# Value tiles of the first two sequence quarters projected during the key and query pass

## Chip, cores and metric

One Trainium2 chip, all 8 of its cores, one batch element on each; the cores exchange nothing. The time is that of the slowest core, in device microseconds, and the figure for a kernel is the median of its runs. The kernel before takes 2154.31 us (3 runs, 2153.89 to 2156.17).

## The reference

Two layers, each on x of 2048 x 1024 per core:

```python
h = adaln(rms_norm(x, g_mix), sh1, sc1)
q_a, k_a, v_a, q_b, k_b, v_b, gate_a, gate_b = jnp.split(h @ w_in, IN_OFFSETS, axis=-1)
q_a, k_a, q_b, k_b = ...             # per head of 64: rms_norm, then rope
y_a = swa_attention(q_a, k_a, v_a, sinks) @ w_o_swa     # window 128, 8 query heads, 2 key/value heads
y_b = moba_attention(q_b, k_b, v_b) @ w_o_moba          # 8 heads, own block of 256 and top 3 past blocks
mixed = jax.nn.sigmoid(gate_a) * y_a + jax.nn.sigmoid(gate_b) * y_b
x = x + gt1[:, None, :] * (mixed @ w_out)
h = adaln(rms_norm(x, g_mlp), sh2, sc2)
x = x + gt2[:, None, :] * (jnp.square(jax.nn.relu(h @ w_up)) @ w_down)
```

The shifts, scales and gates (sh1 to gt2) are `silu(c) @ w_ada + b_ada`, six vectors of 1024 per layer. The values v_a and v_b have 2 x 64 and 8 x 64 columns.

## The kernel before

The sequence is cut into four quarters s = 0 to 3 of 512 tokens. `make_plan` writes one list of items; every engine walks that same list in order and executes what of each item is its own. So the order of the list is the order of each engine's queue, and semaphores do the rest. A PSUM bank is handed out by `Ring` objects: whoever takes a bank waits for the event that let it go.

Key and query pass, one per layer. 52 tiles (13 per quarter: four of `kb`, four of `qa`, four of `qb`, one of `ka`) are pipelined over ticks t = 0 to 54. In tick t TensorE does, in this order: for tile t-3 a rotation matmul (`qk3`, line 883), the first four of eight projection matmuls of tile t (`qk1`, line 873), for tile t-1 the sum of squares (`qk2`, line 879), and the other four of tile t. ScalarE squares (line 1080) and takes the reciprocal root (line 1086). VectorE does three 128 x 512 operations per tile: normalize (line 1222), times sine (line 1231), add (line 1234); for each of the four `kb` tiles of a quarter it also reduces the finished key tile (line 1242, and after the fourth line 1251). GpSimd multiplies by the cosine (line 1425). `qk1` of tile t needs the bank that line 1222 frees of tile t-3. In layer 0 the same ticks carry the norms of quarters 1 to 3 (squares on ScalarE line 1054, small operations on GpSimd lines 1406 and 1409, scaling on GpSimd line 1415, transposes on TensorE line 860, evictions on ScalarE line 1073) and the stream of adaLN columns (`ada`: a load of w_ada into a ring of three slots, GpSimd line 1390; 16 narrow matmuls, line 847). Layer 1 has only the norm of quarter 3 there, from tick 12.

Value tiles (`v_tile`): four of 128 tokens x 512 columns per quarter (line 893, eight matmuls of 512 columns) and one of 4 x 128 tokens x 128 columns (line 898, 32 matmuls of 128 columns). The five of quarter 0 run in ticks 46, 48, 50, 52 and 54 and ScalarE copies them out (lines 1093, 1095). The other fifteen are the filler of the first attention stage: `v_fill` gives TensorE one tile at a time between the score groups of quarter 0, and VectorE copies them out (lines 1259, 1261). GpSimd writes the column of ones beside the values once per layer (`ones`, line 1374) in tick 46.

First attention stage (quarter 0): 12 groups, four for the sliding window and eight for MoBA. A group is: scores (lines 911, 925), filler, transposes of the last finished head pair (line 957), and the probabilities times values of the group before (line 947). The exponential is ScalarE's (line 1103), masks (1271, 1275) and normalization (1284 to 1297) are VectorE's. There is one accumulator, banks 4 and 5: the first step of a head pair waits until VectorE has normalized the pair before. The filler loop hands out tiles while their cost sum is below total * (group + 1) / 12; a tile counts 8, the total is 120, so groups get 2, 1, 1, 1, 2, 1, 1, 1, 2, 1, 1, 1 tiles. The first group of the next quarter's attention has no filler.

DMA queues: weights and w_ada go through GpSimd's, x, the cosine/sine table (`cs_load`, line 1463) and the gates' store (line 1469, 1024 values of 4 bytes) through SyncE's. The table of quarter s may be loaded once quarter s-2 is done; in layer 0 SyncE reaches `cs_load` of quarter 2 only after the gates' store. The value weights `vb` (1 MB) are loaded in tick 20 of layer 0, and during the MLP before in layer 1.

## Time and profile before

| | us |
|---|---|
| median of 3 runs | 2154.31 |
| the profiled execution's own time | 2150.06 |
| its span on the slowest core (core 0) | 2148.3 |
| TensorE busy on that core | 1957.6 (91%) |
| VectorE, ScalarE, GpSimd busy | 1035.3, 845.5, 688.1 |
| layer 0: key and query pass, first attention stage (core 0) | about 60 to 258, 258 to 302 |
| layer 1: the same | about 1137 to 1279, 1279 to 1323 |

All positions are microseconds from the start of the span. A row of a timeline gives start, duration, engine, line, operation, and in brackets the idle time before it with what ended it. TensorE's matmuls overlap their neighbours, so the time a matmul costs is the distance from its start to the next one's.

### The profile page before, as it was taken

Reading aid. Unit: us, or ns where it says so; the run is one execution under the profiler, and the core shown is the slowest. Engines: PE = TensorE matmul, PEld = TensorE weight load, DVE = VectorE, ACT = ScalarE, POOL = GpSimd, SP = SyncE. Lnnn points to the kernel's source line nnn. Section 1 sums busy time; section 2 is a strip of 40 time slices with the busy share of each in tenths; the row PEclk is TensorE's granted clock in tenths of the full one; section 3 lists DMA queues with packets and bytes.
Section 4 is the critical chain, followed back from the end, with each engine's and each line's share of the span. In section 5 each row is a group of like instructions: output and inputs, shape, how many; then the busy total and the mean of one; then the engine's idle time right before and its main releaser. Section 6 shows DMA issues by size and latency. Waiting matters only on the chain.

```text
span 2148.3 us, 42139 instructions; the slowest of 8 cores (2133.7 to 2148.3 us)
## 1 busy us (share of the span) xinstructions
PE 1957.6 (91%) x12902; PEld 946.2 (44%) x13132; DVE 1035.3 (48%) x1870; ACT 845.5 (39%) x1277; POOL 688.1 (32%) x657
## 2 busy tenths in 40 slices
PE   1787898999999999999999898899999999999997
PEld 1233454444444444444443345444544444444443
DVE  2466765433255334343557876543325543333433
ACT  2555445566644111111245654556664411111110
POOL 1566300101024444444445540010102433334334
PEclk9898999999999999999999999999999999999999
DMA  9674650110034534434662035011003331313112
GB/s 174 178 91 76 89 102 4 38 40 2 2 79 109 89 58 77 64 68 76 109 123 67 24 53 106 2 41 40 2 2 79 89 59 20 60 20 58 22 69 89
DMA packets 40434, 136.94 MB, mean 64 GB/s; under 512 B 8356, under 2 KB 8484, under 8 KB 33060
## 3 DMA queue, kind: packets, MB, share of 16 engines
q0 software_dynamic: 21936, 85.11, 24.2%
q1 hardware_dynamic: 18292, 49.13, 7.3%
q8 instruction: 124, 2.03, 0.4%
q14 instruction: 82, 0.67, 0.1%
HBM read 202.00 MB, written 17.32 MB: 102 GB/s over the span
## 4 chain that ended last, share of the span: by engine, by line
PE 79%; issue 6%; DVE 5%; DMA 5%; POOL 2%; ACT 2%; DVEq 0%; another core or an unknown queue 0%; POOLq 0%; ACTq 0%; SPq 0%
PE PS L1016 20%; PE PS L1008 20%; PE PS L981 10%; PE PS L989 5%; PE PS L998 5%; PE PS L947 4%; PE PS L873 3%; PE PS L925 3%; PE PS L921 2%; PE PS L893 2%; DMA SB<-w_kvq 2%; DMA SB<-cs 2%; PE PS L860 1%; DVE SB L1234 1%; DVE SB L1222 1%
## 5 line engine op out<-in xcount | busy, mean ns | idle before, releaser
L1433 POOL TENSOR_TENSOR SB<-SB 128x512 f32<-128x512 f32 x320 | 407.5, 1274 | 1088.1 <-DVE SB L1353 1087.9
L1016 PE MATMUL PS<-SB 128*128 128x512 bf16 x2004 | 478.2, 379 | 4.4 <-DVE SB L1359 1.8
L1008 PE MATMUL PS<-SB 128*128 128x512 bf16 x2001 | 476.4, 379 | 2.8
L1116 ACT ACTIVATE SB<-PS 128x512 f32<-128x512 f32 x256 | 152.7, 597 | 672.8 <-PE PS L1008 672.8
L1103 ACT ACTIVATE SB<-PS 128x1024 bf16<-128x1024 f32 (+3 forms) x382 | 329.4, 914 | 163.7 <-PE PS L925 106.6
L1359 DVE SCALAR_TENSOR_TENSOR SB<-PS,SB 128x512 bf16<-128x512 f32 x256 | 176.9, 691 | 408.9 <-ACT SB L1116 408.9
L1016 PEld LDWEIGHTS PS<-SB 128*128 128x128 bf16 x2048 | 199.8, 98 | 244.5 <-issue 4.7
L1353 DVE TENSOR_TENSOR SB<-PS,SB 128x512 f32<-128x512 f32 x320 | 220.7, 690 | 173.2 <-PE PS L1016 110.4
L1008 PEld LDWEIGHTS PS<-SB 128*128 128x128 bf16 x2048 | 196.3, 98 | 229.2 <-issue 0.2
L981 PE MATMUL PS<-SB 128*128 128x512 bf16 x1002 | 238.3, 379 | 11.3 <-DVE SB L1343 4.8
L873 PE MATMUL PS<-SB 128*128 128x512 bf16 x793 | 215.3, 394 | 19.1 <-DVE SB L1222 7.7
L1343 DVE SCALAR_TENSOR_TENSOR SB<-SB,PS 128x512 f32<-128x512 f32 x128 | 87.7, 685 | 262.7 <-PE PS L989 261.2
L981 PEld LDWEIGHTS PS<-SB 128*128 128x128 bf16 x1024 | 96.6, 98 | 132.6 <-issue 22.4
L1425 POOL TENSOR_TENSOR SB<-SB 128x512 f32<-128x512 bf16 x104 | 121.0, 1165 | 90.5 <-DVE SB L1222 85.1
L1109 ACT ACTIVATE SB<-PS 128x512 f32<-128x512 f32 x128 | 76.5, 597 | 177.1 <-PE PS L981 162.1
L989 PE MATMUL PS<-SB 128*128 128x512 bf16 x458 | 120.5, 380 | 8.3 <-issue 7.8
L947 PEld LDWEIGHTS PS<-SB 128*128 128x128 bf16 x2672 | 105.0, 97 | 49.0 <-issue 18.7
L873 PEld LDWEIGHTS PS<-SB 128*128 128x128 bf16 x808 | 78.6, 100 | 108.4 <-issue 35.8
L947 PE MATMUL PS<-SB 128*128 128x65 bf16 x2672 | 115.8, 193 | 10.2 <-DVE SB L1275 6.0
L998 PE MATMUL PS<-SB 128*128 128x512 bf16 x488 | 117.5, 391 | 6.2 <-DVE SB L1347 3.0
L1086 ACT ACTIVATE SB<-PS,SB 128x512 f32<-128x512 f32 x104 | 71.6, 689 | 113.6 <-PE PS L879 108.5
L925 PE MATMUL PS<-SB 64*128 64x512 bf16 (+3 forms) x640 | 103.9, 346 | 3.4 <-ACT SB L1103 2.5
(106 smaller groups left out, 1629.5 us busy)
## 6 DMA issues: line engine op xcount, KB each, us to landing
SB<-x SPq DMA_DIRECT2D x32, 512.0 KB, 6.9
SB<-w_up POOLq DMA_DIRECT2D x16, 1024.0 KB, 8.4
SB<-w_down POOLq DMA_DIRECT2D x16, 1024.0 KB, 8.4
SB<-w_ada POOLq DMA_DIRECT2D x24, 512.0 KB, 11.6
SB<-w_ada POOLq DMA_DIRECT2D x48, 256.0 KB, 4.3
SB<-w_kvq POOLq DMA_DIRECT2D x8, 1024.0 KB, 15.6
SB<-w_gate POOLq DMA_DIRECT2D x8, 1024.0 KB, 9.4
xsp<-SB SPq DMA_DIRECT2D x16, 512.0 KB, 3.4
```

The source lines that it names most:

```text
L873: ins = e.matmul(ps(it.t.b, 512), w[:, k, it.p * 128:it.p * 128 + 128], h[:, k], start=k == 0, stop=k == 7)
L925: ins = e.matmul(ps(b + hf, 512)[:, q0:512], kT[r, p, ks], A[r, 4 + p, q0:512], start=not s_['bias'], stop=True)
L947: ins = e.matmul(ps(4 + b, 260)[:, j * 65:(j + 1) * 65], p_[:, b, j * 128:(j + 1) * 128], V[:, c, hd], start=s_['first'] and j == 0, stop= ...
L981: ins = e.matmul(ps(it.t.b, 512), w[:, k, jc:jc + 128], h[:, k], start=k == 0, stop=k == 7)
L989: ins = e.matmul(ps(it.t.b, 512), w[:, k, it.j * 128:(it.j + 1) * 128], A[:, 4 * it.gi + k], start=k == 0, stop=k == 3)
L998: ins = e.matmul(ps(it.t.b, 512), m[:, k, it.tq * 128:(it.tq + 1) * 128], w[:, k], start=k == 0, stop=k == 7)
L1008: ins = e.matmul(ps(it.t.b, 512), w[:, k, fc:fc + 128], h[:, k], start=k == 0, stop=k == 7)
L1016: ins = e.matmul(ps(it.t.b, 512), u[:, f, it.tq * 128:(it.tq + 1) * 128], w[:, f], start=f == 0, stop=f == 7)
L1103: e.activation(out=Pb(s_['n'])[:, :, q0:512], in_=ps(s_['t'].b, 2, 512)[:, :, q0:512], func=AF.Exp, scale=SCALE).then_inc(sem['pexp'], 1)
L1353: e.tensor_tensor(out=yt(it.n), in0=ps(it.t.b, 512), in1=G[:, it.hf * 512:(it.hf + 1) * 512], op=ALU.mult).then_inc(sem['ytmp'], 1)
L1359: e.scalar_tensor_tensor(out=ub(it.ub)[:, it.f], in0=ps(it.t.b, 512), scalar=0.0, in1=sqb(it.n), op0=ALU.is_gt, op1=ALU.mult).then_inc(sem ...
L1433: e.tensor_tensor(out=xh, in0=xh, in1=yt(it.n), op=ALU.add).then_inc(sem['xadd'], 1)
```

## The change

Ten value tiles, those of quarters 0 and 1, now run in the ticks of the key and query pass and are copied out by ScalarE; ten are left as filler of the first attention stage (total 80, so groups get 1, 1, 1, 1, 1, 0, 1, 1, 1, 1, 1, 0 tiles). In layer 0 the ticks are 27, 29, 41, 46 to 51 and 53; in layer 1 every second one from 27 to 45. For that the w_ada ring of layer 0 moves out of the value buffer, the ones are written in two halves (ticks 22 or 26, and 46), and layer 0 loads `vb` in tick 12 in place of 20.

```diff
-ADA_RING = (KV + 20480, TR + 3296)
+ADA_RING = ((S0, S0 + 4096, S0 + 12288), (TR + 3296, TR + 5344))
+V_TICKS = ((27, 29, 41, 46, 47, 48, 49, 50, 51, 53), (27, 29, 31, 33, 35, 37, 39, 41, 43, 45))
...
-            sem = 'vd' if s else 'vd0'
+            sem = 'vd' if s > 1 else 'vd0'
...
-            if l == 0 and t in (2, 6, 20):
-                add('w_load', l=0, w={2: 'qb', 6: 'kva', 20: 'vb'}[t], free=('xnq', 1))
+            if l == 0 and t in (2, 6, 12):
+                add('w_load', l=0, w={2: 'qb', 6: 'kva', 12: 'vb'}[t], free=('xnq', 1))
...
+            if t == (26 if l else 22):
+                add('ones', half=0, free=state['mlp_last'] if l else None)
             if t == 46:
-                add('ones', free=state['xn_free'][1] if l else state['ada_last'])
+                add('ones', half=1, free=state['xn_free'][1])
...
-            if t in (46, 48, 50, 52, 54):
-                v_tile(l, 0, (t - 46) // 2, tr)
+            if t in V_TICKS[l]:
+                i = V_TICKS[l].index(t)
+                v_tile(l, i // 5, i % 5, tr)
...
-            for s in (1, 2, 3):
+            for s in (2, 3):
...
-                return v_fill(), 120
+                return v_fill(), 80
...
-                elif it.k == 'v' and it.s == 0:
+                elif it.k == 'v' and it.s < 2:
...
-                        e.copy(out=V[:, it.p, 0:8, 0:64], in_=ps(it.t.b, 8, 64)).then_inc(sem['vd0'], 1)
+                        e.copy(out=V[:, it.s * 4 + it.p, 0:8, 0:64], in_=ps(it.t.b, 8, 64)).then_inc(sem['vd0'], 1)
...
-                    e.memset(V[:, :, :, 64:65], 1.0).then_inc(sem['ones'], 1)
+                    e.memset(V[:, 8 * it.half:8 * it.half + 8, :, 64:65], 1.0).then_inc(sem['ones'], 1)
```

## Rows read from the trace of the kernel before

**Rows 1.** The view of all cores: span and mean granted TensorE clock.

```profile
core 0: 2148.3 us, clock 0.986
...
core 7: 2147.5 us, clock 0.984
```

**Rows 2.** Layer 1, ticks 27 to 45: busy PE, PEld, DVE, ACT, POOL; clock, DMA.

```profile
1207.00:1258.00 51.00, 47.82 (x208) 19.10 (x212) 46.27 (x74) 26.88 (x42) 24.90 (x23) 1.00 0.20 42
```

**Rows 3.** Timeline of VectorE, layer 1: tiles 26, 28, 29, 31, 32 and 51.

```profile
1209.35 0.74 DVE L1222 SCALAR_TENSOR_TENSOR SB<-PS,SB 128x512 bf16<-128x512 f32 x1
...
1214.51 0.74 DVE L1222 SCALAR_TENSOR_TENSOR SB<-PS,SB 128x512 bf16<-128x512 f32 x1
...
1217.42 0.74 DVE L1222 SCALAR_TENSOR_TENSOR SB<-PS,SB 128x512 bf16<-128x512 f32 x1
...
1223.82 0.75 DVE L1222 SCALAR_TENSOR_TENSOR SB<-PS,SB 128x512 bf16<-128x512 f32 x1
...
1225.96 0.74 DVE L1222 SCALAR_TENSOR_TENSOR SB<-PS,SB 128x512 bf16<-128x512 f32 x1
...
1273.97 0.75 DVE L1222 SCALAR_TENSOR_TENSOR SB<-PS,SB 128x512 bf16<-128x512 f32 x1
```

**Rows 4.** Timeline of TensorE, layer 1: a wait after `kb` tiles, value tiles, the end.

```profile
1221.78 1.02 PE L873 MATMUL PS<-SB 128*128 128x512 bf16 x4 [0.82 <-DVE SB L1222]
...
1255.36 1.89 PE L893 MATMUL PS<-SB 128*128 128x512 bf16 x8
...
1261.48 1.89 PE L893 MATMUL PS<-SB 128*128 128x512 bf16 x8
...
1267.60 1.89 PE L893 MATMUL PS<-SB 128*128 128x512 bf16 x7
...
1272.65 0.38 PE L879 MATMUL PS<-SB 128*128 128x512 bf16 x1 [0.78 <-ACT SB L1080]
1273.09 1.89 PE L893 MATMUL PS<-SB 128*128 128x512 bf16 x8
1274.82 0.59 PE L883 MATMUL PS<-SB 128*128 128x512 bf16 x2
...
1278.77 0.39 PE L911 MATMUL PS<-SB 64*128 64x512 bf16 x2 [1.38 <-DVE SB L1234]
```

**Rows 5.** Timelines, layer 0's first attention: scores of groups 5 to 7, a normalization.

```profile
276.85 0.34 PE L925 MATMUL PS<-SB 64*128 64x256 bf16 x4
...
279.93 0.57 PE L925 MATMUL PS<-SB 64*128 64x512 bf16 x4
...
282.61 0.34 PE L925 MATMUL PS<-SB 64*128 64x256 bf16 x4
...
277.88 0.69 DVE L1297 TENSOR_TENSOR SB<-PS,SB 128x512 bf16<-128x512 f32 x1 [0.17 <-DVE SB L1286]
```

**Rows 6.** Timelines, layer 0: table waits of core 0 and core 7, `ada` of tick 18.

```profile
172.07 0.70 DVE L1231 TENSOR_TENSOR PS<-PS,SB 128x512 f32<-128x512 f32 x1 [5.76 <-DMA SB<-cs]
...
176.39 1.87 PE L873 MATMUL PS<-SB 128*128 128x512 bf16 x4 [6.88 <-DVE SB L1222]
...
168.73 0.70 DVE L1231 TENSOR_TENSOR PS<-PS,SB 128x512 f32<-128x512 f32 x1 [1.64 <-DMA SB<-cs]
...
127.08 0.54 PE L847 MATMUL PS<-SB 128*128 128x1 bf16 x16
```

**Rows 7.** DMA issues at 135 and 142 us, then the gates' store issued at 133.0.

```profile
SB<-w_kvq POOLq DMA_DIRECT2D x1, 1024.0 KB, 23.1
...
SB<-w_ada POOLq DMA_DIRECT2D x1, 512.0 KB, 19.2
...
DMA to landing us min/median/max: 28.9/28.9/28.9
```

**Rows 8.** TensorE after a wait in layer 0, and the stretch behind it (columns as Rows 2).

```profile
206.28 1.28 PE L873 MATMUL PS<-SB 128*128 128x512 bf16 x4 [3.26 <-ACT SB L1073]
...
207.00:210.00 3.00, 2.78 (x23) 1.35 (x23) 0.75 (x1) 0.83 (x2) 0.00 (x0) 0.50 0.02 5
```

More of the change, by code:

```diff
@@ L933, in _ @@
                             if it.s == 0:
-                                e.wait_ge(sem['vd0'], 5 * (it.l + 1))
+                                e.wait_ge(sem['vd0'], 10 * it.l + 5)
                             else:
-                                e.wait_ge(sem['vd'], 15 * (it.l + 1))
-                            e.wait_ge(sem['ones'], it.l + 1)
+                                e.wait_ge(sem['vd0'], 10 * (it.l + 1))
+                                e.wait_ge(sem['vd'], 10 * (it.l + 1))
+                            e.wait_ge(sem['ones'], 2 * (it.l + 1))
                         if s_['m'] is not None:
@@ L1087, in _ @@
                                  bias=epsc).then_inc(sem['rsq'], 1)
-                elif it.k == 'v' and it.s == 0:
+                elif it.k == 'v' and it.s < 2:
                     got(e, it.t)
-                    if it.p == 0:
-                        e.wait_ge(sem['ones'], it.l + 1)
+                    if it.s == 0 and it.p == 0:
+                        e.wait_ge(sem['ones'], 2 * it.l + 1)
                     if it.p < 4:
-                        e.copy(out=V[:, it.p, 0:8, 0:64], in_=ps(it.t.b, 8, 64)).then_inc(sem['vd0'], 1)
+                        e.copy(out=V[:, it.s * 4 + it.p, 0:8, 0:64], in_=ps(it.t.b, 8, 64)).then_inc(sem['vd0'], 1)
                     else:
-                        e.copy(out=V[:, 0:4, 8:10, 0:64], in_=ps(it.t.b, 4, 2, 64)).then_inc(sem['vd0'], 1)
+                        e.copy(out=V[:, it.s * 4:it.s * 4 + 4, 8:10, 0:64], in_=ps(it.t.b, 4, 2, 64)).then_inc(sem['vd0'], 1)
                 elif it.k == 'att_qk':
@@ L1253, in _ @@
                     ins.then_inc(sem['km'], 1)
-                elif it.k == 'v' and it.s:
+                elif it.k == 'v' and it.s > 1:
                     got(e, it.t)
-                    if it.s == 1 and it.p == 0:
-                        e.wait_ge(sem['ones'], it.l + 1)
+                    if it.s == 2 and it.p == 0:
+                        e.wait_ge(sem['ones'], 2 * (it.l + 1))
                     if it.p < 4:
@@ L1372, in _ @@
                 elif it.k == 'ones':
-                    e.wait_ge(sem[it.free[0]], it.free[1])
-                    e.memset(V[:, :, :, 64:65], 1.0).then_inc(sem['ones'], 1)
+                    if it.free is not None:
+                        e.wait_ge(sem[it.free[0]], it.free[1])
+                    e.memset(V[:, 8 * it.half:8 * it.half + 8, :, 64:65], 1.0).then_inc(sem['ones'], 1)
                 elif it.k == 'first_ada_load':
@@ L1389, in _ @@
                     slot, wd = it.m % ADA_SLOTS[it.l], ADA_W[it.l]
-                    e.dma_start(out=bf(ADA_RING[it.l] + slot * wd * 2048, wd, 1024), in_=ada_d[it.l, it.c:it.c + wd].rearrange(
+                    e.dma_start(out=bf(ADA_RING[it.l][slot], wd, 1024), in_=ada_d[it.l, it.c:it.c + wd].rearrange(
                         'c p n -> p c n')).then_inc(sem['d_ada%d_%d' % (it.l, slot)], 16)
```

2 lines of the change are left out of this document (1 added, 1 removed).

## Prediction

> **What bounds the kernel now.** I began with the view of all cores: core 0 is the slowest at 2148.3 us and core 7 is 0.8 behind it [rows 1], so a gain that only core 0 gets is worth 0.8 us at most. Then the table of busy times: TensorE is busy 91% of the span, so the question is where the other 9% lies and whether a value tile can be put there. The sums by stretch of layer 1's ticks 27 to 45 show TensorE busy 47.8 and VectorE 46.3 of 51 us [rows 2]: two engines nearly even. VectorE's timeline says who leads. An ordinary tick lasts 2.14 us (1223.82 to 1225.96), one with a key reduction 2.91 (1214.51 to 1217.42) [rows 3]. TensorE's own pace shows where it leads: from the value tile at 1261.48 to the one at 1267.60 are 6.12 us for two ticks and one tile. A tile costs 1.73 (1273.09 to 1274.82), so a tick at TensorE's pace is 2.20 [rows 4]. So ordinary ticks have no hole to speak of; the holes are in the four ticks per quarter with a reduction (0.7 us each, 1.3 in the fourth), where TensorE waits for VectorE (0.82 at 1221.78) [rows 4]. The tile of tick 46, right behind such a block, disturbs nothing; those of ticks 48 and 50 lengthen VectorE's next tick by about 1.6 to 1.75. The tiles of ticks 52 and 54 lie in the drain, where TensorE would otherwise wait for the last rotations, and even so it waits 1.38 more [rows 4].
>
> In the first attention stage a group with one tile lasts 3.08 or 2.68 us (276.85, 279.93, 282.61) [rows 5] and TensorE's matmuls follow one another with gaps of 0.3: TensorE bounds it. There a tile taken away is worth its 1.73, unless the group then waits for something else.
>
> **The change, part by part.** TensorE's work stays the same; only its idle time can change.
>
> Attention stage, per layer. Five tiles go. Three go from groups that had two (0, 4, 8) and keep one: 3 x 1.73 = 5.2, and the gap of 0.3 before a second tile goes with them in at least two, 0.6. Group 5 keeps none. Its products wait for the one accumulator: the products before end where the group begins (276.85), the normalization then ends at 277.88 + 0.69 = 278.57, some 1.5 us after them with the transpose's hand-over [rows 5]. The scores cover 0.35 of that, so about 1.15 us of waiting appears and 1.73 - 1.15 = 0.6 is saved. Group 11 likewise, with a shorter MoBA normalization (1.2 in place of 1.5): 0.9 saved. Sum 7.3; bounds 5.2 (empty groups give nothing and no gap closes) and 8.65 (five full tiles). I take 7.1, nearer the sum of the groups.
>
> Layer 1, key and query pass. From VectorE's tile 26 (1209.35) to the first score matmul (1278.77) are 69.4 us [rows 3, 4]. After: 19 ticks carry ten tiles at TensorE's pace, because the tiles come every second tick and fill the reduction blocks only evenly (four ticks with two tiles: 4 x 2.20 + 3.46 = 12.3 for TensorE, about 3 x 2.91 + 3.5 = 12.2 for VectorE). That is 19 x 2.20 + 17.3 = 59.1. Six ticks without tiles: 13.2. The drain from tile 51 (1273.97) to the scores is 4.8 now; without the tile of tick 52 ahead of the rotation at 1274.82 VectorE starts 0.7 earlier: 4.1 [rows 3, 4]. Sum 76.4, so +7.0. Bounds: +4.1 if VectorE's lag swallows every tile in and next to a reduction block, +8.65 if none is swallowed. ScalarE takes 0.6 per tile for the copy and has more than 1 us free per tick; it hides it.
>
> Layer 0, key and query pass. Tiles 27 and 29 come ahead of TensorE's long wait for the cosine table of quarter 2 (6.88 us on core 0) [rows 6]; on core 7 VectorE waits 1.64 for the table and GpSimd's norm work stretches the next ticks, so the 3.46 us are covered there too. Tile 41 lies in a reduction block. Cost 0; if that cover were gone, 5.2. Ticks 46 to 51 get a tile each instead of three: +3 x 1.73 = 5.2, less the 0.78 us wait of tick 51, which the tile of tick 51 fills, less 0.7 in the drain [rows 4] (layer 0 repeats these rows); +3.7, and 0.5 because tile 41 uses slack that tile 46 uses now: +4.2.
>
> The load of `vb`, tick 12 for tick 20. It now shares the queues with the gates' store (28.9 us to landing), and lands after 23.1; w_ada behind it needs 19.2 [rows 7]. In the quiet stretch near 106 us it disturbs less, and the gates' store and then the table come sooner. On core 0 the 5.76 us wait of VectorE goes (part is already used by tiles 27 and 29): -5. On core 7 it is worth -0.9, since GpSimd comes right behind [rows 6]. Bounds 0 and the full waits. Of what is queued behind the moved load on GpSimd (cosine products, norm scaling, w_ada loads), the issue takes 0.6 us, hidden. The ones no longer wait for the last `ada`; nothing waited for them: 0. The Trainium skill, page "DMA: Bandwidth & Descriptors", section "Queues, rings and completion order", says a DMA engine takes turns between its queues packet by packet. By that rule the move helps the store and the table. The same page, section "Specifications", says pieces under 512 bytes are slow because they are read, modified and written; by that rule the store is slow by itself and the -0.9 and -5 shrink towards 0.
>
> Clock. Where TensorE stood 3.26 us before 206.28, the granted clock was 0.50 from 207 to 210 [rows 8], the lower level of 1.2 GHz, and matmuls there took twice as long: about 1.7 us lost. In layer 1 no tile is left in the drain: TensorE has four matmuls in 6.5 us. In layer 0 it stands some 3 us ahead of the scores. I put +1.7 in each layer (bounds 0 and 3.4), and 0.5 altogether for the waits of groups 5 and 11.
>
> Sum for core 7: layer 0 -7.1 + 4.2 - 0.9 + 1.7 = -2.1; layer 1 -7.1 + 7.0 + 1.7 = +1.6; plus 0.5: 0.0. Core 0: -4.1 more. So core 7 leads, at 2147.5 against 2148.3 of core 0 now: -0.8. The profiled execution took 2150.06, 1.8 over its span, and lies 4.25 below the median of the runs; carried to that median 2154.31 - 0.8 = **2153.5**.
>
> **The rivals.** Faster: the holes are filled as meant. The clock doesn't fall after the drains (-3.4), and attention gives back nearly all (8.2 in place of 7.1, -2.2), and the table stall, where the slowest core has it, goes. From -0.8 that is -6.4: 2148. For it: TensorE bounds the attention, and waits of 1.38 cost no clock now [rows 4]. Against: a drain with no tile is far longer than that.
>
> Slower, first: the empty and thin groups. With one tile a group, sliding-window groups are at the same time bound by VectorE (mask, copy, normalization about 3.4 us), so attention gives 5.2 per layer (+3.8), and the clock falls in both drains for twice as long (+3.4). -0.8 + 7.2 = +6.4: 2160.7. It decides once attention returns less than about 5.5 us per layer. Against: the VectorE copies of these tiles go too.
>
> Slower, second: the early `vb` load is as slow at 106 us as at 135. Then w_ada issued at 112.7 lands 19.2 later, at 131.9, while `ada` of tick 18 wants it at 127.08 [rows 6, 7]: TensorE waits 4.8 us, up to 12 on others, and the clock falls: +6.5 to +14, 2160 to 2168. Against: DMA is quiet there.
>
> That the change doesn't do what it says can be left aside: the list fixes the order.
>
> **How the numbers follow.** A measurement of this kernel can tell about 0.2%, 4.3 us, from no change. Forecast (within 4.3 of now, by the sum) 0.50; faster rival 0.31; thin groups 0.13; slow load 0.06. Faster 0.31, same 0.50, slower 0.19. The range keeps the faster rival to 2146.5 and the thin groups to 2160; about 2 in 10 is left out.
>
> **What the profile will show.** Layer 1: first score matmul minus VectorE's tile 26, 76 us (69.4 now); attention stage to the first gate matmul, 37 (44.1 now). Layer 0: the same stage 36.7 (43.8 now); ticks 45 to 51, 20 us (15.9 on cores without the w_ada wait). Table waits gone on every core; granted clock at the lower level behind both drains. Wrong would be: layer 1's pass growing by less than 4 (VectorE's lag swallows more), no fall of the clock, table waits as before, or a wait of `ada` before 150 us.

## The result, and the profile after

The kernel with the change is slower. Paired with the kernel before on the same chip, the ratio is 1.0055 with a 95% interval of 1.0035 to 1.0075, some +12 us on 2154. Of its four runs two were disturbed by a lower clock on one die (2241.22 and 2328.91 us), so the median of 2204.22 says little; the two others took 2167.23 and 2163.78, and the profiled one is the 2167.23. The forecast was 2153.5, with a range to 2160.0; 0.55% on the median before are some 2166.

The view of all cores, after (against [rows 1]):

```profile
core 0: 2151.4 us, clock 0.980
...
core 5: 2165.5 us, clock 0.979
...
core 7: 2162.8 us, clock 0.979
```

Core 5 is now the slowest, by 14 us over core 0, and the mean clock of the cores is 0.979 to 0.985, against 0.984 to 0.989 before. The time is best read in stages. The table is worked out from the start times in the timelines: tile n stands for VectorE's normalization of key and query tile n (line 1222 before, 1230 after), "exp" for the stage's first exponential, "tanh n" for the n-th gate tile. Each number is the median over the eight cores, in us, the largest core in brackets where it tells something.

| stage | layer 0 before | after | layer 1 before | after |
|---|---|---|---|---|
| tiles 13 to 26 | 46.2 (47.8) | 48.9 (52.3) | 36.5 | 37.4 |
| tiles 26 to 39 | 46.2 (52.0) | 46.1 (47.6) | 31.6 | 40.6 |
| tiles 39 to 45 | 19.7 | 20.1 | 16.7 | 18.4 |
| tiles 45 to 51 | 15.9 | 20.8 | 16.4 | 13.6 |
| tile 51 to exp | 5.4 | 4.6 | 5.4 | 4.8 |
| exp to tanh 0, the first attention | 45.0 | 44.0 | 45.4 | 43.7 |
| tanh 0 to 16 | 102.4 | 102.8 | 102.2 | 103.5 |
| tanh 16 to 32 | 105.6 | 105.1 | 104.1 | 106.1 |
| tanh 32 to 48 | 93.0 | 93.4 | 93.0 | 93.6 |
| tanh 48 to the MLP | 67.2 | 68.1 | 67.2 | 68.2 |

The passes pay what was forecast. What is missing is the first attention's share: the stage gets 1.0 and 1.7 us shorter. The prediction named 7.1 for it, and even with all of its clock loss (1.7 and half of 0.5 per layer) counted in this stage 5.1 would be left. The stages behind it, which the prediction did not look at, grew too. Of these, tanh 16 to 32 takes about 104 or about 106 us from core to core (103.9 to 105.9 in the kernel before), so its median shows little; tanh 0 to 16 took 101.0 to 102.8 before, and 102.8 to 103.9 in layer 1 after; the last two spread by 0.2 at most.

The schedule of layer 0 is the same in experiments 3, 5 and 7 below as here, but for the banks in 5. Their medians of the first attention are 43.4, 42.7 and 43.2, against 44.0: one execution of this stage is good to about 1.3 us, and why it spreads is seen below.

Layer 1's pass on core 0, VectorE's tiles 26 and 51 (answering [rows 3]):

```profile
1200.63 0.74 DVE L1230 SCALAR_TENSOR_TENSOR SB<-PS,SB 128x512 bf16<-128x512 f32 x1
...
1273.27 0.74 DVE L1230 SCALAR_TENSOR_TENSOR SB<-PS,SB 128x512 bf16<-128x512 f32 x1
```

TensorE in the drain behind it and at the start of the attention, same core (answering [rows 4]); the number in brackets is idle time and its releaser:

```profile
1274.26 0.38 PE L890 MATMUL PS<-SB 128*128 128x512 bf16 x1 [1.75 <-DVE SB L1230]
1277.31 0.61 PE L918 MATMUL PS<-SB 64*128 64x512 bf16 x2 [2.67 <-DVE SB L1242]
1277.85 3.60 PE L900 MATMUL PS<-SB 128*128 128x512 bf16 x8
...
1282.06 1.90 PE L900 MATMUL PS<-SB 128*128 128x512 bf16 x8
```

From 1200.63 to 1277.31 are 76.7 us. The drain now holds two waits of 1.75 and 2.67 us, and the first value tile behind it takes 3.60 where the next takes 1.90. On the eight cores it takes 3.08 to 3.60 in layer 1; before it took 1.89.

The attention of layer 0 on core 5: TensorE at the starts of groups 0 and 1, 5 with what follows, 11, and the first gate and output matmuls:

```profile
255.20 0.39 PE L918 MATMUL PS<-SB 64*128 64x512 bf16 x2 [2.66 <-DVE SB L1242]
...
258.80 0.90 PE L918 MATMUL PS<-SB 64*128 64x512 bf16 x4
...
268.57 0.57 PE L932 MATMUL PS<-SB 64*128 64x512 bf16 x4
...
271.94 0.46 PE L932 MATMUL PS<-SB 64*128 64x256 bf16 x4
273.88 0.38 PE L965 MATMUL PS<-SB 128*128 128x128 bf16 x4 [1.48 <-DVE SB L1305]
...
275.05 0.55 PE L932 MATMUL PS<-SB 64*128 64x512 bf16 x4
...
289.06 0.34 PE L932 MATMUL PS<-SB 64*128 64x256 bf16 x4
290.96 0.38 PE L965 MATMUL PS<-SB 128*128 128x128 bf16 x4 [1.57 <-DVE SB L1305]
...
292.09 0.60 PE L918 MATMUL PS<-SB 64*128 64x512 bf16 x4
...
295.77 3.62 PE L989 MATMUL PS<-SB 128*128 128x512 bf16 x8
299.18 1.63 PE L997 MATMUL PS<-SB 128*128 128x512 bf16 x4
```

The same core before, groups 0 and 1, 4 to 6, 11 and 12, and the first gate matmul:

```profile
242.79 0.39 PE L911 MATMUL PS<-SB 64*128 64x512 bf16 x2 [1.49 <-DVE SB L1234]
...
246.78 0.61 PE L911 MATMUL PS<-SB 64*128 64x512 bf16 x4
...
256.25 0.57 PE L925 MATMUL PS<-SB 64*128 64x512 bf16 x4
...
261.34 0.34 PE L925 MATMUL PS<-SB 64*128 64x256 bf16 x4
...
264.44 0.55 PE L925 MATMUL PS<-SB 64*128 64x512 bf16 x4
...
280.10 0.34 PE L925 MATMUL PS<-SB 64*128 64x256 bf16 x4
...
283.12 0.60 PE L911 MATMUL PS<-SB 64*128 64x512 bf16 x4
...
286.41 1.89 PE L981 MATMUL PS<-SB 128*128 128x512 bf16 x8
```

Group 4, two tiles before and one after, fell from 5.09 to 3.37, exactly a tile. Group 5, one tile before and none after, lasted 3.10 and lasts 3.11: the 1.73 of matmuls turned into a wait of 1.48 for VectorE's normalization (L1305). Group 11 the same: 3.02 and 3.03. Group 0 gave 0.39 in place of 1.73, because its one tile ran at the lower clock. And the first gate matmuls take 3.62 in place of 1.89. The windows of core 5 name the clock (the number behind POOL's count), over the first tile, a later tile and the first gate matmuls:

```profile
255.50:258.50 3.00, 2.95 (x10) 0.98 (x8) 0.00 (x0) 1.02 (x1) 2.00 (x4) 0.59 0.97 164
259.70:261.30 1.60, 1.60 (x8) 0.73 (x9) 0.63 (x2) 1.60 (x2) 0.00 (x0) 1.00 0.95 179
295.80:299.20 3.40, 3.40 (x11) 1.20 (x10) 0.42 (x1) 0.81 (x1) 0.00 (x0) 0.50 0.89 178
```

Granted 0.59 over the first tile and 0.50 over the gate matmuls, where 0.50 is the level of 1.2 GHz: low behind the drain and again behind group 11.

Core 5 is not every core. All sixteen (eight cores, two layers) wait 1.57 us in group 11, but only eleven have the first gate matmuls below the full clock; on the other five they have it, as before. The first value tile behind the empty group 5 takes 3.0 to 3.6 on nine of the sixteen. In the kernel before every value tile of this stage ran at the full clock, and the gate matmuls did on fourteen of sixteen; the other two, with no wait over 0.71 us in the six before, fell to 3.44 and 3.54. So an empty group makes the fall likely and is not the only way to it. These falls are most of the spread of this stage: core 3 of layer 0, slow behind the drain alone, took 42.8; core 7, with all three falls, 45.1.

Last, the DMA issues around 102 us on core 0 and the gates' store (against [rows 7]):

```profile
SB<-w_kvq POOLq DMA_DIRECT2D x1, 1024.0 KB, 12.7
...
gates<-SB SPq DMA_DIRECT2D x1, 4.0 KB, 11.2
```

The load of `vb` lands after 12.7 us (23.1 before) and the store after 11.2 (28.9). No core waits for the table any more (five did before, 0.9 to 5.8 us). TensorE of core 4 waits 0.72 for w_ada, the only such wait between 70 and 150 us on any core:

```profile
123.79 0.54 PE L854 MATMUL PS<-SB 128*128 128x1 bf16 x16 [0.72 <-DMA SB<-w_ada]
```

In tiles 13 to 26 ScalarE on core 5 stands three times for what the profile calls `remote`, a releaser that is none of the core's engines:

```profile
142.42 0.69 ACT L1094 ACTIVATE SB<-PS,SB 128x512 f32<-128x512 f32 x1 [2.62 <-remote]
...
146.02 0.69 ACT L1094 ACTIVATE SB<-PS,SB 128x512 f32<-128x512 f32 x1 [2.42 <-remote]
148.79 0.60 ACT L1088 ACTIVATE SB<-PS 128x512 bf16<-128x512 f32 x1 [2.09 <-remote]
```

### The profile page after: what moved, and what is told of

The parts are those of the page before. It is cut to its first block, busy times and chain, and to the rows that moved or that the text cites. A ratio compares the mean times of both kernels' runs of the same rounds, so it can differ in the third digit from the quotient of the medians.

```text
span 2165.5 us, 42420 instructions; the slowest of 8 cores (2151.4 to 2165.5 us)
## 1 busy us (share of the span) xinstructions
PE 1992.8 (92%) x13132; PEld 950.8 (44%) x13132; DVE 1031.8 (48%) x1860; ACT 851.6 (39%) x1287; POOL 687.8 (32%) x659
## 4 chain that ended last, share of the span: by engine, by line
PE 81%; DVE 5%; issue 5%; DMA 3%; ACT 2%; POOL 2%; another core or an unknown queue 0%; DVEq 0%; POOLq 0%; ACTq 0%
PE PS L1024 20%; PE PS L1016 19%; PE PS L989 10%; PE PS L880 5%; PE PS L997 5%; PE PS L1006 5%; PE PS L955 4%; PE PS L932 3%; PE PS L900 3%; PE PS L928 2%; DMA SB<-w_kvq 2%; PE PS L867 1%; DMA SB<-w_ada 1%; PE PS L886 1%; DVE SB L1279 1%
## 5 line engine op out<-in xcount | busy, mean ns | idle before, releaser
L1024 PE MATMUL PS<-SB 128*128 128x512 bf16 x2048 | 481.8, 379 | 2.6 <-DVE SB L1367 2.2
L1016 PE MATMUL PS<-SB 128*128 128x512 bf16 x2048 | 483.2, 380 | 0.2
L989 PE MATMUL PS<-SB 128*128 128x512 bf16 x1024 | 245.0, 382 | 8.6 <-DVE SB L1351 6.1
L880 PE MATMUL PS<-SB 128*128 128x512 bf16 x808 | 217.0, 393 | 8.9 <-ACT SB L1081 6.9
L997 PE MATMUL PS<-SB 128*128 128x512 bf16 x512 | 132.9, 382 | 0.2
L1006 PE MATMUL PS<-SB 128*128 128x512 bf16 x512 | 120.5, 388 | 5.0 <-DVE SB L1355 3.0
## 6 DMA issues: line engine op xcount, KB each, us to landing
SB<-w_kvq POOLq DMA_DIRECT2D x8, 1024.0 KB, 13.2
```

The lines of the kernel that those rows point to most:

```text
L880: ins = e.matmul(ps(it.t.b, 512), w[:, k, it.p * 128:it.p * 128 + 128], h[:, k], start=k == 0, stop=k == 7)
L989: ins = e.matmul(ps(it.t.b, 512), w[:, k, jc:jc + 128], h[:, k], start=k == 0, stop=k == 7)
L997: ins = e.matmul(ps(it.t.b, 512), w[:, k, it.j * 128:(it.j + 1) * 128], A[:, 4 * it.gi + k], start=k == 0, stop=k == 3)
L1006: ins = e.matmul(ps(it.t.b, 512), m[:, k, it.tq * 128:(it.tq + 1) * 128], w[:, k], start=k == 0, stop=k == 7)
L1016: ins = e.matmul(ps(it.t.b, 512), w[:, k, fc:fc + 128], h[:, k], start=k == 0, stop=k == 7)
L1024: ins = e.matmul(ps(it.t.b, 512), u[:, f, it.tq * 128:(it.tq + 1) * 128], w[:, f], start=f == 0, stop=f == 7)
```

## The experiments

The theory after the result: the attention returns little because a group without a tile waits for VectorE instead, and because the empty drain and the empty groups lower TensorE's clock behind them. The rival: every tile removed is worth its time, and the loss has another place. Stage times are the medians over the cores, as in the table. Experiments 2, 3, 5, 6 and 9 have no ratio to the kernel before: each is read from the stages of one profiled execution. Of an edit only the lines that matter are shown; all but 1 and 11 are built on the kernel after.

**1. The load of `vb` alone.**

```diff
-            if l == 0 and t in (2, 6, 20):
+            if l == 0 and t in (2, 6, 12):
```

> The kernel before with one edit: the load of vb is issued in tick 12 in place of tick 20. Stage times are medians over the eight cores, taken between VectorE's multiplications of the key and query tiles (tile n) in layer 0: tiles 13 to 26 last 46.2 us before and 48.9 after the whole change, tiles 26 to 39 last 46.1 (longest core 52.0) and 46.1 (longest 46.8). My theory: the move alone explains both. The wait for the cosine table goes on every core, so the longest of tiles 26 to 39 falls to about 46.5, and tiles 13 to 26 grow by 2 to 3 us, because the table's transfer now comes earlier, at the moment when the engines fetch instructions at 141 to 149 us. Sum for the slowest core: within 3 us of the kernel before. Rival: the longer tiles 13 to 26 come from the tiles at ticks 27 and 29 or the new rings of w_ada; then they stay at 46.2 here and the kernel is 2 to 4 us faster than before.

Ratio to before 1.0016 (0.9987 to 1.0046). Layer 0's tiles 26 to 39 take at most 46.3 (52.0 before), tiles 13 to 26 take 51.0 (46.2; 45.7 to 55.5 over the cores). Both appear with this edit alone, without the tiles at ticks 27 and 29 and without the new rings, and no net gain is left. How firmly the second belongs to it is taken up in experiment 11. Against this kernel the whole change, with its tiles at ticks 27 and 29, takes 46.1 us for tiles 26 to 39 where this takes 45.9: those two tiles cost next to nothing.

**2. What five tiles are worth in the attention.** The placement of before (and `vb` in tick 20), with the five tiles of quarter 1 left out of the computation; GpSimd fills their place with ones in layer 0 and layer 1 leaves it alone.

```diff
-V_TICKS = ((27, 29, 41, 46, 47, 48, 49, 50, 51, 53), (27, 29, 31, 33, 35, 37, 39, 41, 43, 45))
+V_TICKS = ((46, 48, 50, 52, 54), (46, 48, 50, 52, 54))
...
-            for s in (2, 3):
-                for i in range(5):
-                    v_tile(l, s, i, fr)
-                    yield 8
+            for j in range(len(V_TICKS[l]) + 5, 20):
+                v_tile(l, j // 5, j % 5, fr)
+                yield 8
```

> The placement of before (quarter 0's value tiles in ticks 46, 48, 50, 52, 54, so the drain behind the last key and query tile keeps its two), and ten filler tiles in the first attention as after. The five value tiles of quarter 1 are left out altogether (ones stand in their place), so 10 of 40 value tiles are missing. It isolates what five tiles are worth in the attention. From the first exponential to the first tanh: before 45.0 us in layer 0 and 45.4 in layer 1, after 44.0 and 43.7. My prediction's term (-7.1) would give 37.9 and 38.3. Theory now: the three groups with two tiles give back 1.73 each, the groups without a tile (5 and 11) give nothing because VectorE's normalization ends when it did, and the wait of 1.5 us in group 11 lowers the clock of the gate matmuls behind it (+1 to +2): 45.0 - 5.2 + 1.4 = 41.2, layer 1 the same. Rival: the attention of one tile a group is bound by VectorE all through; then 43.5 or more even with the drain full.

From exp to tanh 0: 41.6 and 41.3, so -3.4 and -4.1 with the drain as before. The forecast from the groups was 41.2; the prediction's 37.9 and the rival's 43.5 are both off. Five tiles, 8.65 us of matmuls, are worth about four here. Three cores of layer 1 kept the full clock throughout, though each waited in group 11; this is core 1, that wait and the gate matmuls:

```profile
1314.46 0.38 PE L968 MATMUL PS<-SB 128*128 128x128 bf16 x4 [1.61 <-DVE SB L1308]
...
1318.83 1.89 PE L992 MATMUL PS<-SB 128*128 128x512 bf16 x8
```

They took 40.3, 40.3 and 40.4 us, 5.1 less than before: three tiles of 1.73, and nothing for the tiles of groups 5 and 11. The other five lost 0.8 to 2.1 of it again, with the gate matmuls at a lower clock.

**3. The drain filled in layer 1.** Two superfluous tiles in ticks 52 and 54.

```diff
+V_DUP = ((), (52, 54))
...
+            if t in V_DUP[l]:
+                v_tile(l, 1, 0, tr)
```

> The kernel after, and in layer 1 the tile of quarter 1's first value rows computed twice more, in ticks 52 and 54 (3.46 us of extra matmuls in the drain); layer 0 is unchanged and is the control. Theory: TensorE standing 5 of 6.5 us in the drain is what drops the granted clock to 0.50 behind it, and the first value tile of the attention then takes 3.5 in place of 1.9 us. With the drain filled the first value tile takes 1.9, the stretch from the last key and query tile to the first exponential grows from 4.8 to about 5.4 as before, and that from the first exponential to the first tanh falls from 43.7 to about 42.1: in sum some 1 us less, though TensorE computes 3.46 us more. Rival: the clock falls there for another reason (the pass with a tile in every second tick); then the first tile stays at 3.5, the stage at 43.7, and the drain's 0.6 is added.

Layer 1: tile 51 to exp 5.4 (4.8), exp to tanh 0 42.0 (43.7). The kernel does 3.46 us more matmuls and the two stages together get 1.1 shorter; the control, layer 0's attention, is 43.4 where it was 44.0, so of the 1.1 some 0.6 may be chance. TensorE's timeline of core 0 at the attention's start:

```profile
1288.55 0.39 PE L921 MATMUL PS<-SB 64*128 64x512 bf16 x2 [1.26 <-DVE SB L1247]
1288.99 1.89 PE L903 MATMUL PS<-SB 128*128 128x512 bf16 x8
```

The first tile takes 1.89 where it took 3.60, and 1.89 on all eight cores, where after it took 3.08 or more on all eight. It is the empty drain that lowers the clock.

**4. Six tiles, in holes and in the drain.**

```diff
-V_TICKS = ((27, 29, 41, 46, 47, 48, 49, 50, 51, 53), (27, 29, 31, 33, 35, 37, 39, 41, 43, 45))
+V_TICKS = ((27, 29, 41, 46, 52, 54), (29, 31, 43, 46, 52, 54))
```

The other 14 tiles of each layer are fillers.

> Six value tiles per layer in the key and query pass instead of ten: layer 0 in ticks 27, 29, 41, 46, 52, 54, layer 1 in ticks 29, 31, 43, 46, 52, 54 (beside the reductions, and in the drain); 14 filler tiles in the first attention; vb in tick 12 as in the kernel after. Theory: a tile in an ordinary tick costs its 1.7 us, a tile beside a reduction or in the drain nothing. Against before, the tiles of ticks 48 and 50 go (-3.3 per layer), the clock does not fall behind the drain, and one filler tile goes (-1.7 per layer, if it leaves a group that had two): -5 per layer in all, less some 2.7 for the longer tiles 13 to 26 of layer 0: 2154 - 7 = 2147. Rival: tiles beside reductions delay VectorE as well and cost 1 us or more each: no gain over before (2150 to 2156). Layer 1, tiles 13 to 51: 64.7 before, theory 64 to 65 minus 3.3 = 61.4, rival 64 or more.

Ratio 0.998 (0.9965 to 0.9994): faster than before, by 4 us where 7 were expected. Layer 1's tiles 26 to 39 cost +1.0 (two tiles beside a reduction), 39 to 45 +0.2, 45 to 51 fell from 16.4 to 13.2. Yet tanh 48 to the MLP stayed at 68.2, as after, with another placement. That stretch was 67.2 and 67.3 in the first experiment, which has 15 filler tiles, and 68.2 or 68.3 in experiments 2 to 4, which have 10 or 14. The next one looks at that.

**5. The banks.** The ring of the fillers' two PSUM banks starts at the other one.

```diff
-        fr = one(6, 7)
+        fr = one(7, 6)
```

> The kernel after with one edit: the ring of two PSUM banks that serves the fillers of the attention starts with bank 7 in place of bank 6. From the last tanh stage's first tile to the first up projection's square (first tanh of quarter 3 to the first tile of the MLP) every kernel with an even number of filler value tiles took 68.1 to 68.2 us, and those with 15 took 67.2. Theory: 15 tiles left the ring of banks 6 and 7 at the other bank than 10 or 14 do, and so the matmuls of the output projection behind the attention wait 1.0 us for a bank that VectorE still reads. With the start turned this stretch is 67.2 in both layers again, and the stretch before it (quarter 3's gates) 93.0 in place of 93.4 and 93.6. Rival: it is the clock or the changed order of value tiles; then 68.1 stays.

67.2 in both layers. tanh 32 to 48 stayed at 93.3 and 93.6, so that part of the guess fell. The place on core 0, where the output projection begins behind layer 1's attention, first after, then with the banks turned:

```profile
1669.86 13.97 PE L1006 MATMUL PS<-SB 128*128 128x512 bf16 x62 [1.01 <-DVE SB L1351]
```

```profile
1681.15 13.97 PE L1009 MATMUL PS<-SB 128*128 128x512 bf16 x64
```

Ten filler tiles instead of fifteen are an odd number fewer. Every later filler tile of the layer sits in the other bank, and 300 us later that costs 1.0 us of waiting, per layer.

**6. The empty groups elsewhere.** Groups 6 and 10 without a tile, in place of 5 and 11.

```diff
+V_FILL = ((1, 1, 1, 1, 1, 1, 0, 1, 1, 1, 0, 1), (1, 1, 1, 1, 1, 1, 0, 1, 1, 1, 0, 1))
...
+                if s == 0 and V_FILL[l]:
+                    want = 8 * sum(V_FILL[l][:gi + 1])
```

> The kernel after, with the two groups without a value tile at 6 and 10 in place of 5 and 11 (the ten filler tiles otherwise one to a group). Theory: groups 5, 7, 9 and 11 begin the products of a new accumulation, which wait for VectorE's normalization of the one before (1.4 to 1.6 us in groups 5 and 11 of after); groups 6, 8 and 10 carry on an accumulation and have nothing to wait for. So groups 6 and 10 without a tile take 1.0 to 1.4 us in place of 2.8, and the stage from the first exponential to the first tanh falls from 44.0 and 43.7 to 41.0 to 41.5, also because the gate matmuls behind group 11 find the full clock. Rival: an empty group is bound by VectorE's masks and copies or by the exponentials whichever it is; then the stage stays within 1 us of 44.0 and 43.7.

exp to tanh 0: 42.1 and 42.3, against 44.0 and 43.7 after and 42.7 to 43.4 in the three other executions of layer 0's placement of after; layer 1's tanh 0 to 16 went from 103.5 to 101.9. The direction is that of the theory, the mechanism is not. TensorE on core 5, layer 0, groups 6 and 7, and the first gate matmuls:

```profile
275.10 0.55 PE L937 MATMUL PS<-SB 64*128 64x512 bf16 x4
275.99 0.43 PE L960 MATMUL PS<-SB 128*128 128x65 bf16 x6 [0.33 <-DVE SB L1288]
276.92 0.29 PE L937 MATMUL PS<-SB 64*128 64x256 bf16 x2 [0.51 <-ACT SB L1116]
277.62 0.23 PE L937 MATMUL PS<-SB 64*128 64x128 bf16 x2 [0.42 <-ACT SB L1116]
278.12 1.89 PE L905 MATMUL PS<-SB 128*128 128x512 bf16 x8 [0.26 <-issue]
...
280.59 0.55 PE L937 MATMUL PS<-SB 64*128 64x512 bf16 x4
...
294.82 1.89 PE L994 MATMUL PS<-SB 128*128 128x512 bf16 x8
296.54 1.03 PE L1002 MATMUL PS<-SB 128*128 128x512 bf16 x4
```

Groups 6 and 7 together last 280.59 - 275.10 = 5.49 us, with three waits of 0.3 to 0.5 on VectorE's masks and ScalarE's exponentials; after, with a tile in each, they lasted 5.69. So an empty group saves about 0.2 us here too. What this placement gains is the clock at the gates: the gate matmuls take 1.89 and 1.03 on core 5, against 3.62 and 1.63, 2.3 us less, and on fifteen of the sixteen they are at the full clock, where after it was five. In part the fall only moves: on seven of the sixteen a value tile behind group 6 or 10 takes 2.65 to 3.31 us. In experiment 10, with the same groups empty, it is fourteen of sixteen, as here on core 6 of layer 1 behind group 6, whose waits are 0.34, 0.51 and 0.41:

```profile
1301.78 3.55 PE L905 MATMUL PS<-SB 128*128 128x512 bf16 x8 [0.21 <-issue]
```

**7. Layer 1 as before.**

```diff
-V_TICKS = ((27, 29, 41, 46, 47, 48, 49, 50, 51, 53), (27, 29, 31, 33, 35, 37, 39, 41, 43, 45))
+V_TICKS = ((27, 29, 41, 46, 47, 48, 49, 50, 51, 53), (46, 48, 50, 52, 54))
```

Layer 1 has its 15 filler tiles again.

> Layer 0 as in the kernel after, layer 1's value tiles as in the kernel before (ticks 46, 48, 50, 52, 54 and 15 filler tiles). Theory: layer 1's share of the loss is +7.1 in the pass, -1.7 in the attention and about +1 to +3 from the banks and the clock, so this kernel is some 7 to 8 us faster than after and 4 to 5 slower than before: 1.002. Layer 1's stages go back to 31.6, 16.7, 16.4, 5.4 and 45.4. Rival: the loss is mostly layer 0's (the load of vb and the ticks 46 to 51); then it stays at 1.004 or more.

Ratio 1.0014 (1.0002 to 1.0026), +3 us; layer 1's stages from tile 26 on are within 0.6 us of those of before, but for tanh 16 to 32, which stands at its other value. Of the +12, about 9 are layer 1's and 3 layer 0's.

**8. Tiles only where TensorE stood.**

```diff
-V_TICKS = ((27, 29, 41, 46, 47, 48, 49, 50, 51, 53), (27, 29, 31, 33, 35, 37, 39, 41, 43, 45))
+V_TICKS = ((25, 27, 29, 38, 41, 46, 52, 54), (29, 31, 43, 46, 52, 54))
...
-        fr = one(6, 7)
+        fr = one(7, 6)
```

Twelve and fourteen filler tiles are left, so no group is empty.

> Value tiles only where TensorE stood before: layer 0 in ticks 25, 27, 29, 38, 41, 46, 52, 54 (25 and 38 right ahead of its waits of 3.26 us for the next quarter's normalized rows), layer 1 in 29, 31, 43, 46, 52, 54; 12 and 14 filler tiles; the two banks of the fillers turned as in the run beside it. Theory: against before, layer 0's pass gets 3.1 shorter (the tiles of ticks 48 and 50) and its attention 5 (three groups with two tiles become one-tile groups); layer 1's pass 2 and its attention 1.5; tiles 13 to 26 of layer 0 cost 2.7 more: -9 in all, 2145 on the scale of 2154, ratio 0.996. Rivals: the two tiles ahead of the waits delay the ticks that the waits cover no more than in part (+1.7 each), giving 2149; or layer 0 gets worse because GpSimd and ScalarE lead there and ScalarE's copies of the tiles hold back the norm (2152 or more).

Ratio 0.9935 (0.9911 to 0.9958): some 14 us faster than the kernel before, on a chip where before took about 2161 us and this one 2145.62 to 2152.13. It is the fastest version of the study. Layer 0's ticks 45 to 51 12.8 (15.9 before, 20.8 after), exp to tanh 0 39.8 (45.0, 44.0), and tiles 26 to 39 44.4 (46.2), though they carry a tile more than after. 45.0 - 39.8 = 5.2 are three tiles of 1.73: a tile taken from a group that has two is worth all of it. Layer 1 has 32.5, 13.4 and 43.9 (31.6, 16.4 and 45.4 before, in tiles 26 to 39, 45 to 51 and exp to tanh 0). These six differences add up to -13.7 us, and the other stages take some 2 of it back: the stages account for the ratio within its interval. In neither layer did a value tile of the attention run at a lower clock, on any core. TensorE on core 5 at that tile, where the kernel before waits 3.26 for ScalarE's normalization [rows 8]:

```profile
195.42 1.89 PE L903 MATMUL PS<-SB 128*128 128x512 bf16 x8 [0.48 <-ACT SB L1084]
197.15 0.38 PE L893 MATMUL PS<-SB 128*128 128x512 bf16 x1
198.42 1.02 PE L883 MATMUL PS<-SB 128*128 128x512 bf16 x4 [0.89 <-ACT SB L1084]
```

Two waits of 0.48 and 0.89 in place of one of 3.26.

**9. No filler tiles at all.** All ten filler tiles are left out of the computation.

```diff
-V_TICKS = ((27, 29, 41, 46, 47, 48, 49, 50, 51, 53), (27, 29, 31, 33, 35, 37, 39, 41, 43, 45))
+V_TICKS = ((27, 29, 41, 46, 47, 48, 49, 50, 51, 53), (27, 29, 31, 33, 35, 39, 41, 43, 52, 54))
...
-            for s in (2, 3):
-                for i in range(5):
-                    v_tile(l, s, i, fr)
-                    yield 8
+            for j in range(20, 20):
+                v_tile(l, j // 5, j % 5, fr)
+                yield 8
```

GpSimd fills the values of quarters 2 and 3 with ones.

> The kernel after (layer 1 with its tiles of ticks 37 and 45 moved to 52 and 54, so that the drain is filled there) with all ten filler value tiles of each layer's first attention left out; ones stand in place of the values of quarters 2 and 3. It shows the floor of that stage without any value tile. After's stage, first exponential to first tanh, is 44.0 and 43.7; with one tile in ten of twelve groups at full clock (the run with the empty groups at 6 and 10) 42.1 and 42.3. My prediction said each tile taken from the stage is worth its 1.73 us: ten fewer would give 42.2 - 17.3 = 25. Theory now, from the run with the empty groups at 6 and 10, where group 6 fell from 2.8 to 1.8 but group 7 grew from 2.9 to 3.7 with waits for ScalarE's exponentials: a pair of MoBA groups takes some 5.5 us whether it has one tile or two, because ScalarE's exponentials and VectorE's normalization set the pace; so the stage lasts 36 to 39 us in layer 1. Rival: the waits were a matter of one empty group between full ones; then 25 to 32.

exp to tanh 0: 36.7 in both layers. The window of that stage in layer 1, core 0 (columns as before, clock 0.54):

```profile
1286.70:1323.50 36.80, 27.72 (x229) 14.40 (x228) 19.67 (x53) 21.45 (x28) 2.14 (x5) 0.54 1.02 182
```

So this is the length of the chain of scores, exponentials, masks and products at the lower clock, which the stage without tiles has nearly throughout; at the full clock it may be shorter, which no run shows. Twelve tiles, no group empty (experiment 8), add 39.8 - 36.7 = 3.1 us to it for 20.8 of matmuls; the next three add 5.2, their full time.

**10. Does the account close?** After, ten tiles in each pass, with the three side effects mended.

```diff
-V_TICKS = ((27, 29, 41, 46, 47, 48, 49, 50, 51, 53), (27, 29, 31, 33, 35, 37, 39, 41, 43, 45))
+V_TICKS = ((27, 29, 41, 46, 47, 48, 49, 50, 51, 53), (27, 29, 31, 33, 35, 39, 41, 43, 52, 54))
...
-        fr = one(6, 7)
+        fr = one(7, 6)
```

Groups 6 and 10 are the empty ones, as in 6.

> Does the account close? The kernel after with its three side effects mended and its ten tiles per layer kept in the pass: the fillers' two banks turned, the empty groups at 6 and 10, and in layer 1 two tiles moved into the drain (ticks 37 and 45 to 52 and 54). From the single runs: banks -1.0 per layer, empty groups -1.9 in layer 0's attention and -1.4 with -1.6 behind it in layer 1, drain +0.6 and -1.7 in layer 1, and two tiles fewer in ticks that TensorE leads. Sum about -8 against after; against before 1.001 to 1.002, the rest being layer 0's ticks 46 to 51 and layer 1's pass, which the attention does not give back. Rival (there is another loss that I have not found): ratio 1.004 or more.

Ratio 1.0025 (1.0012 to 1.0038): 6.5 us back of the 8 that I had added up, give or take some 5 by the two intervals. The forecast of 1.001 to 1.002 lies mostly in the interval's lower half. The banks are back (67.2 twice), layer 1's attention is 41.2, layer 0's 42.8. The rest is the passes, which cost more than the attention returns even so. The account closes within that uncertainty and no closer: the clock is not mended in layer 0, whose drain is still empty, nor behind the empty groups (experiment 6).

**11. `vb` late.**

```diff
-            if l == 0 and t in (2, 6, 20):
+            if l == 0 and t in (2, 6, 34):
```

> The kernel before with one edit: the load of vb in tick 34 in place of tick 20 (its first tile is in tick 46). With it in tick 12 tiles 13 to 26 of layer 0 took 51.0 us (45.7 to 55.5) in place of 46.2 (45.6 to 47.8). Theory: what lengthens them is the cosine table's transfer, which without vb ahead of it comes at the moment of the instruction fetches; so here too the table's waits go (tiles 26 to 39 46.3 at the most) and tiles 13 to 26 take 48 to 51: no gain, ratio 0.999 to 1.002. Rival: it is vb's own transfer in tick 12, or chance from one execution to the next; then tiles 13 to 26 take 46 to 47 and the slowest core gains 2 to 5 us, ratio 0.998.

Ratio 1.0007 (0.9994 to 1.002). The table waits go as well (tiles 26 to 39 at most 47.6), and tiles 13 to 26 take 48.5 (45.7 to 51.8). These tiles spread from 46 to 55 us over cores and executions, so medians say little; the waits of ScalarE for `remote` in them say more. Over 2 us of them stood on 1 core of 16 in the two kernels with the load in tick 20 (before and experiment 2), on 49 of 88 in the eleven with tick 12, and on 4 of 8 here. So they come with the move, forward or back, and not from `vb`'s own transfer in tick 12. That what ScalarE waits for is an instruction fetch held up by the table's transfer stays likely and not shown. And they are not all of it: experiment 2, with the new rings and the load in tick 20, took 48.3 to 49.9 on the six cores that had none.

The waits for the table themselves stood on 10 of those 16 cores and on none of the 96 others. What is shown: the waits for the table can be had away at no cost and with no gain, whether `vb` moves forward or back.

**12. Ten tiles in layer 0's holes.**

```diff
-V_TICKS = ((27, 29, 41, 46, 47, 48, 49, 50, 51, 53), (27, 29, 31, 33, 35, 37, 39, 41, 43, 45))
+V_TICKS = ((24, 25, 27, 29, 37, 38, 41, 46, 52, 54), (29, 31, 43, 46, 52, 54))
...
-        fr = one(6, 7)
+        fr = one(7, 6)
```

Against experiment 8, ticks 24 and 37 are new, and groups 6 and 10 of layer 0 are empty.

> The kernel of the run called fit with two more tiles in layer 0's pass, in ticks 24 and 37 (each waits there 3.26 us for the next quarter, of which one tile covers 1.7), so ten filler tiles in layer 0 with the empty groups at 6 and 10. Theory: the pass does not grow (tiles 26 to 39 stay at 44.4 to 45), and the attention gains nothing either, because a group pair is no shorter without one of its tiles: 39.5 to 40 as in fit (39.8). Ratio as fit, 0.9935. Rival by the prediction's rule (a tile is worth 1.73): layer 0's attention falls to 36.5 and the ratio to 0.992.

Ratio 1.0 (0.9988 to 1.0012): the gain of experiment 8 is gone. Both expectations of the pass failed: tiles 26 to 39 take 50.8 (44.4), 13 to 26 53.5 (47.1). TensorE on core 5, the tiles of ticks 37 and 38:

```profile
208.26 1.95 PE L910 MATMUL PS<-SB 128*128 128x128 bf16 x32 [2.72 <-ACT SB L1086]
...
215.08 1.89 PE L905 MATMUL PS<-SB 128*128 128x512 bf16 x8 [2.72 <-ACT SB L1086]
```

Each waits 2.72 us for ScalarE's norm evictions ahead of its own first matmul. A value tile takes a bank of the same two-bank ring as the normalization's transposes, so the second tile is handed a bank that ScalarE still holds. That the single tile of experiment 8 made the stage shorter because it turned this ring the good way is likely by the same reading; no run turns that ring alone. exp to tanh 0 was 41.1 in layer 0, and 39.6 on the one core where neither a tile nor the gate matmuls ran slow: against 39.8 with twelve tiles, two fewer gained 0.2 at the best, and 1.3 or more were lost on the rest, each of which has a slow tile behind an empty group.

## Why the prediction was wrong

- **Layer 1's pass: right.** 76.4 was forecast for core 0 and 76.7 measured; by stages +7.2 for the +7.0. That TensorE leads by a hair in ordinary ticks, and that holes of 0.7 us by a reduction take only part of a tile, held; experiment 4 put the tile in a hole at 0.5 and at 0.2 us, experiment 8 at 0.45 and 0. In layer 0 tiles 27, 29 and 41 were put at 0 and cost 0.2 for the first two (experiment 1 against after) and at most 0.5 for the third.
- **Layer 0's ticks 46 to 51: right.** 20.8 against a forecast of 20, less 0.8 in the drain: +4.1 for the +4.2.
- **The attention's -7.1: the step that failed.** It rested on "TensorE bounds it", read from a group's matmuls following one another with gaps of 0.3. Its first term, 3 x 1.73 = 5.2 for the groups with two tiles, came out whole (experiment 8, and 5.1 on the cores of experiment 2 with the full clock). The rest of the 7.1 gave nothing, and the clock took back most of the 5.2. On core 5 in layer 0 the way from the first score matmul to the first gate matmul went from 43.6 to 40.6, -3.0. The missing 4.2 of the 7.3 summed group by group are: group 0, whose tile ran at half the clock, 1.34; groups 5 and 11, 1.5 (I had put 0.6 and 0.9, they gave 0); the gaps of 0.3 that were to close, 0.6; the rest 0.8 in groups 1, 6 and 12. Then the gate matmuls took 2.3 more at the lower clock. Experiments 2, 6, 8, 9 and 12 show what I had missed: with one tile a group, the chain through ScalarE and VectorE is about as long as TensorE's work. A group's second tile is worth 1.73, its only one 0 to 0.2. Counting the waits for the accumulator, I named the right engine for groups 5 and 11 and mis-sized it: 1.15 us of wait was forecast in group 5, 1.48 came, and the group kept its length. Part of that stood in the rows: 278.57 - 276.85 is 1.72, not the 1.5 that the prediction took, and would have left 0.36 of saving in place of 0.6.
- **The clock: right in kind, too small.** It fell behind both drains, as stated, and experiment 3 shows that the empty drain does it. The +1.7 there is what was measured on core 0 (3.60 against 1.90). The +0.5 for the empty groups of both layers together is the error: after the wait of 1.57 us in group 11 the gates of layer 0 took 2.3 us more on core 5, eleven of sixteen had such a fall there, and nine had another behind group 5. From the 39.8 of experiment 8 to the 44.0 measured in layer 0 are 4.2 us, and the slow tile behind the drain is 1.3 to 1.7 of them.
- **The load of `vb`: right in its own terms, without effect.** The table waits went on every core, the store of core 0 landed in 11.2 in place of 28.9 us, and `ada` waited on one core alone, 0.72 us where the second slower rival had 4.8 and more, so that rival is out. (A wait of `ada` was among the signs of being wrong; this one is real, and small.) The Trainium skill, page "DMA: Bandwidth & Descriptors", section "Specifications", gives 512 bytes as the least piece for full rate and says that smaller ones are read, modified and written. That does not explain the difference here: the same 4 KB store took 28.9 and 11.2 us on core 0, and 12.2 on core 5 of the kernel before. The same page of the Trainium skill, section "Queues, rings and completion order", has a DMA engine take turns between its queues; the faster landing away from the 1 MB load is in keeping with that, and no run separates it from other causes. But I credited core 0 with -4.1 and took tiles 13 to 26 as given; they grew by 2.7 in the median, and experiments 1 and 11 find no gain of the whole move (1.0016 and 1.0007, both intervals hold 1).
- **Not in the prediction: the banks.** +0.9 and +1.0 (experiment 5), from the parity of the count of filler tiles.
- **Which rival came.** The first slower one: its condition, that attention returns less than 5.5 us per layer, was met with 1.0 and 1.7. It was priced at +6.4, from 5.2 returned and a clock that falls for twice as long, and given 0.13. Its 5.2 is what the runs show at the full clock, and its clock loss of 3.4 per layer is near the 4.2 found in layer 0. The places are others: the tiles that gave nothing are those of the two empty groups, not of the sliding-window groups that it named (groups 2 and 3 last 3.5 and 3.4 us on core 5, before and after), and the clock fell again behind the empty groups and not for longer behind the drain. The result lies beyond it and beyond the range, whose upper end of 2160.0 was that rival's. Its argument against ("the VectorE copies of these tiles go too") was true and not enough.

The sum in hindsight, by runs: layer 0 +3, layer 1 +9 (experiment 7). Turning the banks, moving the empty groups and filling layer 1's drain takes 6.5 of it (experiment 10). The other five are the core of the matter: ten tiles cost 4.1 and 7.2 in the passes against 2.2 to 4.2 that the attention gave back in experiments 2, 6 and 10, and 5.2 if the clock never fell.

## What to carry to other kernels

Before work is moved out of a stage because TensorE looks busy there, find the length of the stage's other chain: leave the work out once and time it, and look at what a group without any of it still lasts. Work moves with profit only from a group that has too much of it to a place where TensorE truly stands, one piece at a time: eight and six tiles so placed gave -0.65% where ten and ten gave +0.55%, and the gain was three second tiles taken from groups that had two and two tiles taken from ticks without a hole. And count three things that no engine's busy time shows: what an idle stretch does to the clock behind it, which bank of a ring every later tile will get, and whether the piece takes its buffer from a ring that somebody else is waiting for.

## What the runs showed of the hardware that was not expected

- Taking TensorE's filler work out of a stage lowers the clock of what is left: with no value tiles the attention of layer 1 ran at a granted 0.54 over 36.8 us, and with 3.46 us of superfluous matmuls in a drain the value tile behind it took 1.89 us on all eight cores in place of 3.08 to 3.60.
- The same schedule does not always lose the clock. A wait of 1.57 us was followed by gate matmuls below the full clock on eleven of sixteen cores and layers (3.62 in place of 1.89 us on core 5), two or three waits of 0.3 to 0.6 us in one group by a slow value tile on seven of sixteen in one execution and fourteen of sixteen in another (experiments 6 and 10), and the kernel before, with no wait over 0.71, still had two of sixteen.
- The same store of 4 KB took 28.9 or 11.2 us to land, and the same load of 1 MB 23.1 or 12.7, at another moment and with other transfers beside them.
- Waits of 2.1 to 2.6 us for a `remote` releaser appeared on ScalarE at 142 to 149 us once the table came earlier. In that stretch of core 5 the DMA view has this row for the queue of instructions: one packet that took 5.0% of 16 engines' 12 us, 9.6 us.

```profile
q8 instruction: 1, 0.02, 5.0%
```
